# The q, k, v projection of a differential attention as three products of split operands, inside the pipelined attention

## Chip, cores and metric

The kernel runs on one core of one Trainium2 chip. The metric is the device time of one execution in microseconds (us); lower is better. A difference of about 0.2% is what a measurement of this kernel can tell from no change.

## What is computed

A hybrid diffusion backbone of two layers takes one step: 128 context tokens and 1024 latent tokens of width 1024 pass through layer 0 (differential attention) and layer 1 (a pooling mixer), each followed by a mixture of 16 experts. All data are float32. The part that is changed is the first half of layer 0:

```python
hp = adaln(xp, norm1_g[l], sp1, cp1)          # context tokens (128, 1024)
hs = adaln(xs, norm1_g[l], ss1, cs1)          # latent tokens (1024, 1024)
q, k, v = jnp.split(h @ w, 3, axis=-1)        # w = attn_wqkv (1024, 3072), 8 heads of 128
s = jnp.einsum('bqhcd,bkhcd->bhcqk', qi, k)   # two maps of 64 per head, after the rotary step
p = jax.nn.softmax(s, axis=-1)
a = p[:, :, 0] - lam * p[:, :, 1]
o = jnp.einsum('bhqk,bkhe->bqhe', a, v)       # latent rows see 1024 latent and 128 cached keys
```

## The kernel before

**Stages.** The program is a row of stages with a barrier between them: `setup_and_norm`, `attention`, `mixer_and_route(0)`, `experts(0)`, and then the same for layer 1. In a stage each of the five engines has its own instruction stream in program order; semaphores join them. No scheduler moves anything: the order written out is the order of issue.

**Setup.** It normalises the nine token tiles of 128 (eight latent, one context), transposes them on TensorE and writes the transposed, modulated activations `hT` (128 partitions x 8 chunks x 1152 tokens), half of the 24 pieces from VectorE (L360), half from ScalarE (L275).

**Attention.** 72 steps k = 9h + n, with 8 heads h and 9 query tiles n (tile 8 is the context tile). The projection runs nine tiles ahead: step k makes the projection of tile k + 9. A prologue projects the nine tiles of head 0. The streams of one step, in their order:
- TensorE: `scores(k)` (L592), `qkv(k+9)` (L554: 8 chunks of 128x128 by 128x384), `turn_a(k-1)` (transposes of the weights, L606), two transposes of rotated q, k, and `times_v(k-1)` (L622). In step n = 8 also `sums` (40 small products, L631).
- VectorE: two row maxima (L795), reciprocal, factor and difference of the two maps (L805, L807, L811), then `rotate(k+9)` (L775, L781, L786).
- ScalarE: two exponentials (L695), three copies of transposed weights (L708), copies of q and k, `values(k+9)` (the copy of v, L669, which waits until L781 of the same tile has run, so that the bank of the projection has been read), `products(h, n)` (L731) in steps n = 0 to 7, and the copy of the result (L717).
- GpSimd: the additions of L538. In the shade of the attention the kernel computes the rest of the modulation vector (10240 numbers from `w_mod`, 1280 per head) without TensorE: for chunk c of the input ScalarE multiplies a tile `wmr` of 128x1280 by SiLU(cond) for both conditions into `prod` (for c = 0 into `acc`), and GpSimd adds `prod` to `acc`. `prod` exists once, so the products of chunk c wait until GpSimd has added those of chunk c - 1, one step earlier.
- SyncE issues the DMAs: tiles of `w_mod` (L489, L490, two buffers), the weights of head h + 2 (L184, three of 512 KB), cache rows and results.

## Time and profile before

| | us |
|---|---|
| median of 3 runs (lowest, highest) | 3681.26 (3679.4, 3681.67) |
| the profiled execution | 3688.61 |
| its span, first to last instruction | 3686.8 |
| the setup ends, the attention issues its first DMA, at | 57.11 |
| the last result of the attention leaves at | 939.33 |
| TensorE: busy in the span, mean granted clock | 3348.8 (91%), 0.941 |
| VectorE, ScalarE, GpSimd: busy in the span | 1480.3, 807.6, 629.1 |

The profile comes from one execution. Its stretch tables give the busy time of each engine and the granted TensorE clock (1.00 is 2.4 GHz, 0.50 is 1.2 GHz); its timeline gives start, duration, line and tiles of each instruction, repeated ones merged (`x16`), and behind them in brackets how long the engine had been idle and who ended that. A TensorE duration has a modelled end, so a piece is measured here from start to start. One float32 product appears as two matmul records. A span on GpSimd is rough.

### The profile page before, as it was taken

To read this page: it belongs to the slowest core of one execution; us is meant where nothing else is said; L and a number is where in the kernel's file an instruction comes from. 1 tells how busy PE (TensorE), PEld (TensorE's weight loads), DVE (VectorE), ACT (ScalarE), POOL (GpSimd) and SP (SyncE) were. 2 spreads that over 40 slices of the span, in tenths; PEclk is the share of its full clock that TensorE was granted. 3 is DMA by queue.
4 is the path that set the end of the run, shared out by engine and by line. 5 is a ranking of instruction groups with operands and counts; after the bars stand their busy time and mean duration, and the time that the engine had idled before them with its cause. 6 is when DMAs were issued, how large, how long until landed. Compare 5 with 4: busy or idle time off the path is not lost. (4 is left out here: it accounts for less than half of the span.)

```text
span 3686.8 us, 57439 instructions
## 1 busy us (share of the span) xinstructions
PE 3348.8 (91%) x23344; PEld 2949.3 (80%) x23344; DVE 1480.3 (40%) x2471; ACT 807.6 (22%) x1794; POOL 629.1 (17%) x526
## 2 busy tenths in 40 slices
PE   7999999997893999999999997274999999999995
PEld 3666666765453999999999997164999999999995
DVE  2455555553356333333333332865333333333332
ACT  2555555565110001001011011220010010110111
POOL 1333333443110000001001001530000010010011
PEclk9999999997895999999999999586999999999997
DMA  5222222122235877877877872156778778778783
GB/s 194 76 77 77 77 75 73 59 67 95 89 113 197 281 261 253 293 257 262 289 251 272 288 242 96 50 197 228 258 253 292 257 263 290 249 272 290 240 276 115
DMA packets 408715, 722.85 MB, mean 196 GB/s; under 512 B 15985, under 2 KB 319762, under 8 KB 408626
## 3 DMA queue, kind: packets, MB, share of 16 engines
q1 hardware_dynamic: 397010, 682.75, 53.5%
q0 software_dynamic: 11616, 38.94, 4.1%
q8 instruction: 53, 0.87, 0.1%
q14 instruction: 36, 0.29, 0.0%
HBM read 673.40 MB, written 48.23 MB: 196 GB/s over the span
## 5 line engine op out<-in xcount | busy, mean ns | idle before, releaser
L1328 PE MATMUL bank<-ex_xT,ring 128*128 128x144 f32 x11264 | 1391.1, 287 | 5.6 <-DVE ex_xT L1404 5.6
L1328 PEld LDWEIGHTS bank<-ex_xT,ring 128*128 128x128 f32 x11264 | 1387.5, 191 | 6.4 <-issue 5.8
L1345 PE MATMUL bank<-ex_hid,ring 128*128 128x144 f32 x5632 | 698.5, 287 | 0.0
L1345 PEld LDWEIGHTS bank<-ex_hid,ring 128*128 128x128 f32 x5632 | 691.6, 190 | 0.9
L538 POOL TENSOR_TENSOR acc<-acc,prod 128x1280 f32<-128x1280 f32 x112 | 321.1, 2889 | 560.7 <-ACT prod L731 560.7
L554 PE MATMUL bank<-wh,hT 128*128 128x384 f32 x1152 | 391.4, 494 | 0.0
L1368 ACT ACTIVATE ex_ge<-bank 128x432 f32<-128x432 f32 (+1 forms) x128 | 64.0, 500 | 1307.7 <-PE bank L1328 1307.7
L1284 POOL DMA_INDIRECT xres_lat<-ex_ye,ex_si x32 | 51.9, 1623 | 1748.3 <-ACT ex_ye L1382 1748.3
L554 PEld LDWEIGHTS bank<-wh,hT 128*128 128x128 f32 x1152 | 214.2, 191 | 165.8 <-issue 32.0
L1418 DVE RECIPROCAL ex_t<-ex_t 128x432 f32<-128x432 f32 (+1 forms) x128 | 336.4, 2628 | 4.5
L1417 DVE TENSOR_SCALAR ex_t<-ex_ge 128x432 f32<-128x432 f32 (+1 forms) x128 | 46.9, 366 | 664.4 <-ACT ex_ge L1368 664.4
L1429 DVE TENSOR_SCALAR ex_yeC<-bank,valC 16x512 f32<-16x512 f32 x64 | 44.7, 734 | 668.1 <-PE bank L1358 668.1
L795 DVE TENSOR_REDUCE nm<-bank 128x1 f32<-128x1152 f32 x144 | 171.8, 1234 | 249.3 <-PE bank L592 249.3
L1376 ACT ACTIVATE ex_yT<-bank,modc 128x128 f32<-128x128 f32 x256 | 95.3, 372 | 767.7 <-PE bank L1345 767.7
L695 ACT ACTIVATE P<-bank,nm 128x1152 f32<-128x1152 f32 x128 | 156.3, 1221 | 135.5 <-DVE nm L795 135.5
L622 PE MATMUL bank<-V,PT 128*128 128x128 f32 x1168 | 173.8, 311 | 8.2 <-ACT PT L708 5.2
L622 PEld LDWEIGHTS bank<-V,PT 128*128 128x128 f32 x1168 | 161.8, 222 | 21.1 <-issue 16.9
L592 PE MATMUL bank<-kT,qT 64*128 64x384 f32 (+1 forms) x800 | 148.5, 502 | 1.8 <-ACT kT L678 1.8
L731 ACT ACTIVATE prod<-wmr,silu 128x1280 f32<-128x1280 f32 x112 | 148.1, 1395 | 0.0
L1423 DVE TENSOR_TENSOR ex_hid<-ex_t,bank 128x432 f32<-128x432 f32 (+1 forms) x128 | 72.5, 567 | 156.6 <-PE bank L1328 156.6
L958 PE MATMUL bank<-wo,mx_oT 128*128 128x512 f32 x288 | 127.2, 600 | 4.0 <-DVE mx_st L1141 2.8
L811 DVE SCALAR_TENSOR_TENSOR P<-P,cneg,P 128x1152 f32<-128x1152 f32 (+1 forms) x72 | 114.4, 1588 | 2.5
(197 smaller groups left out, 2443.6 us busy)
## 6 DMA issues: line engine op xcount, KB each, us to landing
ring<-in_expert_w_gate SPq DMA_DIRECT2D x96, 1536.0 KB, 8.7
ring<-in_expert_w_up SPq DMA_DIRECT2D x96, 1536.0 KB, 12.3
ring<-in_expert_w_down SPq DMA_DIRECT2D x96, 1536.0 KB, 12.4
ring<-in_expert_w_gate SPq DMA_DIRECT2D x32, 1024.0 KB, 6.1
ring<-in_expert_w_up SPq DMA_DIRECT2D x32, 1024.0 KB, 8.6
ring<-in_expert_w_down SPq DMA_DIRECT2D x32, 1024.0 KB, 18.3
wmr<-in_w_mod SPq DMA_DIRECT2D x64, 384.0 KB, 3.7
wmr<-in_w_mod SPq DMA_DIRECT2D x64, 256.0 KB, 3.1
```

The costliest lines, as they stand in the source:

```text
L538: nc.gpsimd.tensor_tensor(acc[:, cond], acc[:, cond], prod[:, cond], ALU.add).then_inc(S["acc_ok"], 1)
L554: last = nc.tensor.matmul(bank[:, qkv_bank(g), 0:3 * VD], hT[:, c, t * P:(t + 1) * P], wh[:, h % 2, c], start=(c == 0), stop=(c == DC - 1))
L592: last[s] = nc.tensor.matmul(bank[:, 3 * s + b, 0:width], qT[s * HD:(s + 1) * HD, h % 2, n * P:(n + 1) * P], kT[s * HD:(s + 1) * HD, h % 2 ...
L622: last = nc.tensor.matmul(bank[:, PV_BANK, 0:VD], PT[:, i * P:(i + 1) * P], V[:, h % 2, j], start=(i == 0), stop=(i == len(tiles) - 1))
L695: nc.scalar.activation(dst[:, 0:KEYS].rearrange("p (b n) -> p b n", b=3), bank[:, 3 * s:3 * s + 3, 0:384], ACT.Exp, bias=nm[:, k % 2, s:s ...
L731: nc.scalar.activation(dst, wm[:, i % 2], ACT.Copy, scale=silu[:, cond, c:c + 1]).then_inc(S["prod_ok"], 1)
L795: nc.vector.tensor_reduce(nm[:, k % 2, s:s + 1], src, AX.XY if n < LAST else AX.X, ALU.max, negate=True).then_inc(mx_done[s], 1)
L811: nc.vector.scalar_tensor_tensor(P0[:, k % 2, 0:kw], P1[:, 0:kw], cneg[:, k % 2:k % 2 + 1], P0[:, k % 2, 0:kw], ALU.mult, ALU.add).then_in ...
L958: last = nc.tensor.matmul(bank[:, b0 + b, :], oT[:, t % 2, c], wo[:, c, b * 512:(b + 1) * 512], start=(c == 0), stop=(c == H - 1))
L1328: last = nc.tensor.matmul(bank[:, banks[j % 2], f * CAP:(f + 1) * CAP], wv[:, c, f * P:(f + 1) * P], xT[:, c], start=(c == 0), stop=(c == ...
L1345: last = nc.tensor.matmul(bank[:, YB[m // 3], (m % 3) * CAP:(m % 3 + 1) * CAP], wv[:, q, m * P:(m + 1) * P], hid[:, f], start=(f == 0), st ...
L1418: step.link(nc.vector.reciprocal(t2[:, 0:n], t1[:, 0:n]))
```

## The change

The projection multiplies split operands. `F32R` is a 4-byte format whose values are rounded to fewer bits of fraction. Of activations and weights a rounded part (`hTh`, `whh`) and the remainder (`hTl`, `whl`) are kept, and each float32 product becomes three: high by high, high by low, low by high.

```diff
+        hTh, wh_at = sb("hTh", [P, DC, N_TOK], persistent_end, F32R)
+        hTl, wh_at = sb("hTl", [P, DC, N_TOK], wh_at, F32R)
+        whl, wh_end = sb("whl", [P, 2, DC, 3 * VD], wh_at, F32R)
+        wraw, _ = sb("wraw", [P, 2, DC, 3 * VD], wh_at)
+        whh, wh_end = sb("whh", [P, 2, DC, 3 * VD], wh_end, F32R)
...
                         for c in range(DC):
-                            last = nc.tensor.matmul(bank[:, qkv_bank(g), 0:3 * VD], hT[:, c, t * P:(t + 1) * P], wh[:, h % 2, c],
-                                                    start=(c == 0), stop=(c == DC - 1))
+                            if t == 0 and c % 2 == 0:
+                                pe.wait_ge(w_lo[h % 2], 4 * (h // 2) + c // 2 + 1)
+                            for i, (x, w) in enumerate(((hTh, whh), (hTh, whl), (hTl, whh))):
+                                last = nc.tensor.matmul(bank[:, qkv_bank(g), 0:3 * VD], x[:, c, t * P:(t + 1) * P], w[:, h % 2, c],
+                                                        start=(c == 0 and i == 0), stop=(c == DC - 1 and i == 2))
```

The weights of head h + 2 are split in steps n = 2 to 5 of head h, a quarter (128x768) in each: `high` on ScalarE between `values` and `products`, `low` on VectorE behind `rotate`. For head 0 all four pieces come at the head of the stage, for head 1 in the prologue.

```diff
+                    def high(h, i):
+                        act.wait_ge(w_in[h % 2], 48 * (h // 2 + 1))
+                        if h >= 2:
+                            act.wait_ge(S["qkv_mm"], TT * (h - 1))
+                        nc.scalar.activation(whh[:, h % 2, 2 * i:2 * i + 2], wraw[:, h % 2, 2 * i:2 * i + 2], ACT.Copy
+                                             ).then_inc(w_hi[h % 2], 1)
...
+                    def low(h, i):
+                        dve.wait_ge(w_hi[h % 2], 4 * (h // 2) + i + 1)
+                        nc.vector.tensor_tensor(whl[:, h % 2, 2 * i:2 * i + 2], wraw[:, h % 2, 2 * i:2 * i + 2],
+                                                whh[:, h % 2, 2 * i:2 * i + 2].bitcast(F32), ALU.subtract).then_inc(w_lo[h % 2], 1)
```

The split operands take space in SBUF, and other tiles shrink: `wmr` and `prod` to 640 columns (`MH`), so that the products of a step come as two units u = 2n and 2n + 1; the result tile `ot` to one buffer; the rotary tables to half. `prod` still exists once, so the products of unit u wait for the additions of unit u - 1, which now stand in the same step.

```diff
+                MH = MW // 2
+                MU = 2 * DC
...
+                    def products(h, u):
+                        i, c = MU * h + u, u // 2
...
+                        elif u > 2:
+                            act.wait_ge(S["acc_ok"], 2 * ((MU - 2) * h + u - 2))
                         for cond in range(2):
-                            dst = acc[:, cond] if c == 0 else prod[:, cond]
+                            dst = acc[:, cond, u % 2 * MH:(u % 2 + 1) * MH] if u < 2 else prod[:, cond]
                             nc.scalar.activation(dst, wm[:, i % 2], ACT.Copy, scale=silu[:, cond, c:c + 1]).then_inc(S["prod_ok"], 1)
...
                         if k < STEPS and n < DC:
-                            products(h, n)
+                            products(h, 2 * n)
+                            products(h, 2 * n + 1)
...
-                        for c in range(1, DC):
-                            pool.wait_ge(S["prod_ok"], 2 * (DC * h + c) + 2)
-                            if c > 1:
-                                pool.wait_ge(S["acc_ok"], 2 * ((DC - 1) * h + c - 1))
+                        for u in range(2, MU):
+                            pool.wait_ge(S["prod_ok"], 2 * (MU * h + u) + 2)
+                            if u > 3:
+                                pool.wait_ge(S["acc_ok"], 2 * ((MU - 2) * h + u - 3))
```

In the setup every piece of the activations goes through a buffer `hfull` (four slots): VectorE writes it from PSUM, ScalarE writes the rounded part, and VectorE (even pieces) or GpSimd (odd pieces) subtracts.

```diff
+                def low_part(eng, ops, n):
...
+                    ops.tensor_tensor(hTl[:, c, cols], hfull[:, n % 4, 0:nt * P], hTh[:, c, cols].bitcast(F32),
+                                      ALU.subtract).then_inc(lo_ok[n % 2], 1)
```

ScalarE, one step of the attention (n = 2 of head 0) before. `P_516` and `P_517` are the two exponentials, `PT` the transposed weights, `ot` the result.

```order
L695 ACTIVATE P_516,ssum<-bank,nm 128x1152
L695 ACTIVATE P_517,ssum<-bank,nm 128x1152
L708 ACTIVATE PT<-bank 128x512 x2
L708 ACTIVATE PT<-bank 128x128
L677 ACTIVATE qT<-bank 128x128
L678 ACTIVATE kT<-bank 128x128
L669 ACTIVATE V<-bank 128x128
L731 ACTIVATE prod<-wmr,silu 128x1280 x2
L717 ACTIVATE ot<-bank,rec 128x128
```

The same step now (line numbers of the changed kernel; `P_635` and `P_636` are the exponentials):

```order
L719 ACTIVATE P_635,ssum<-bank,nm 128x1152
L719 ACTIVATE P_636,ssum<-bank,nm 128x1152
L732 ACTIVATE PT<-bank 128x512 x2
L732 ACTIVATE PT<-bank 128x128
L701 ACTIVATE qT<-bank 128x128
L702 ACTIVATE kT<-bank 128x128
L693 ACTIVATE V<-bank 128x128
L762 ACTIVATE whh<-wraw 128x768
L755 ACTIVATE prod<-wmr,silu 128x640 x4
L741 ACTIVATE ot<-bank,rec 128x128
```

A rounding of 128x768 has come in ahead of the products, and two products of 1280 columns have become two units of two products each. The third of the four waits for GpSimd.

SyncE around the start of head 1 before (the context results, then the next tiles of `w_mod`):

```order
L490 DMA wmr<-in_w_mod 128x768
L184 DMA wh<-in_attn_wqkv 128x8x128 x3
L494 DMA out_new_cache_k<-rotc 128x128
L496 DMA out_new_cache_v<-V 128x128
L482 DMA kc<-in_cache_k 128x128
L483 DMA V<-in_cache_v 128x128
L489 DMA wmr<-in_w_mod 128x512
```

and now:

```order
L514 DMA wmr<-in_w_mod 128x640
L526 DMA heads_lat<-ot 128x8x128
L526 DMA heads_ctx<-ot 128x128
L511 DMA wmr<-in_w_mod 128x512
L512 DMA wmr<-in_w_mod 128x128
L188 DMA wraw<-in_attn_wqkv 128x8x128 x3
L518 DMA out_new_cache_k<-rotc 128x128
L520 DMA out_new_cache_v<-V 128x128
L503 DMA kc<-in_cache_k 128x128
L504 DMA V<-in_cache_v 128x128
L514 DMA wmr<-in_w_mod 128x640
```

The weights of head 3 now stand behind the results of head 0, which are complete only in step n = 0 of head 1, and ahead of the tile of `w_mod` that unit 3 needs in step n = 1.

## Rows read from the trace of the kernel before

**Rows 1.** Stretches: us, busy us per engine (instructions), clock, DMA share, GB/s.

```profile
553.00:645.00 92.00, 91.18 (x467) 63.53 (x466) 47.89 (x72) 51.82 (x103) 35.47 (x13) 0.96 0.24 73
830.00:922.00 92.00, 64.17 (x323) 51.24 (x323) 36.14 (x44) 53.31 (x84) 36.38 (x13) 0.77 0.27 95
```

**Rows 2.** Timeline of one step, 548 to 562 us: start, us, engine, line.

```profile
548.31 5.74 POOL L538 TENSOR_TENSOR acc<-acc,prod 128x1280 f32<-128x1280 f32 x2 [30.95 <-ACT prod L731]
...
549.04 5.43 PE L554 MATMUL bank<-wh,hT 128*128 128x384 f32 x16
...
550.53 1.22 ACT L695 ACTIVATE P<-bank,nm 128x1152 f32<-128x1152 f32 x1 [2.04 <-DVE nm L795]
...
551.80 1.22 ACT L695 ACTIVATE P<-bank,nm 128x1152 f32<-128x1152 f32 x1
...
553.20 0.17 DVE L805 RECIPROCAL rec<-ssum 128x2 f32<-128x2 f32 x1 [1.43 <-issue]
553.40 0.68 DVE L807 SCALAR_TENSOR_TENSOR cneg<-rec,ssum,nlam 128x1 f32<-128x1 f32 x1
...
555.78 0.48 DVE L781 TENSOR_TENSOR m<-bank,stab 128x128 f32<-128x128 f32 x2
...
556.44 0.33 ACT L669 ACTIVATE V<-bank 128x128 f32<-128x128 f32 x1
556.60 2.65 ACT L731 ACTIVATE prod<-wmr,silu 128x1280 f32<-128x1280 f32 x2
...
559.10 0.40 ACT L717 ACTIVATE ot<-bank,rec 128x128 f32<-128x128 f32 x1
...
559.33 2.88 POOL L538 TENSOR_TENSOR acc<-acc,prod 128x1280 f32<-128x1280 f32 x1 [5.27 <-ACT prod L731]
...
561.55 1.22 ACT L695 ACTIVATE P<-bank,nm 128x1152 f32<-128x1152 f32 x1 [2.04 <-DVE nm L795]
```

**Rows 3.** Timeline of the prologue: a tile of the projection, and what follows.

```profile
75.90 5.33 PE L554 MATMUL bank<-wh,hT 128*128 128x384 f32 x16
...
81.06 0.38 PE L566 MATMUL bank<-ident,rot 128*128 128x128 f32 x2
```

**Rows 4.** Groups of GpSimd by shape: busy us, mean ns, idle before, releaser.

```profile
L538 POOL TENSOR_TENSOR acc<-acc,prod 128x1280 f32<-128x1280 f32 x112 | 321.1, 2889 | 560.7 <-ACT prod L731 560.7
...
L1038 POOL TENSOR_TENSOR mx_xt<-mx_xt,mx_gB 128x1024 f32<-128x1024 f32 x9 | 21.2, 2357 | 33.1 <-ACT mx_gB L1047 31.4 <-DMA mx_xt<-xres_lat 1.7
```

**Rows 5.** Groups of VectorE by shape.

```profile
L811 DVE SCALAR_TENSOR_TENSOR P<-P,cneg,P 128x128 f32<-128x128 f32 x8 | 23.6, 2948 | 0.3
...
L1102 DVE TENSOR_TENSOR mx_dg<-ident,mx_pcol 128x512 f32<-128x512 f32 x8 | 5.4, 691 | 7.7 <-PE bank L931 7.7
```

**Rows 6.** Timeline of a step of the last head, which has no projection.

```profile
869.67 1.22 ACT L695 ACTIVATE P<-bank,nm 128x1152 f32<-128x1152 f32 x1 [3.15 <-DVE nm L795]
...
871.13 1.17 PE L606 MATMUL bank<-ident,P 128*128 128x128 f32 x9 [2.88 <-ACT P L695]
...
872.88 3.73 PE L622 MATMUL bank<-V,PT 128*128 128x128 f32 x18 [0.58 <-ACT PT L708]
```

**Rows 7.** Timeline around the last steps of one head.

```profile
502.83 1.22 ACT L695 ACTIVATE P<-bank,nm 128x1152 f32<-128x1152 f32 x1 [2.04 <-DVE nm L795]
...
511.65 0.41 ACT L699 ACTIVATE P<-bank,nm 128x128 f32<-128x128 f32 x1
...
517.42 5.46 PE L631 MATMUL bank<-ones,acc 128*128 128x1 f32 x40
```

**Rows 8.** The weights of a head: issue in the timeline; KB each, median us to landing.

```profile
516.10 2.02 SPq L184 DMA_DIRECT2D wh<-in_attn_wqkv  x3
...
wh<-in_attn_wqkv SPq DMA_DIRECT2D x3, 512.0 KB, 5.3
```

**Rows 9.** Timeline of the setup.

```profile
44.88 4.23 DVE L360 TENSOR_SCALAR hT<-bank,gains,modc 128x512 f32<-128x512 f32 x5 [0.72 <-PE bank L408]
...
50.27 3.83 DVE L360 TENSOR_SCALAR hT<-bank,gains,modc 128x512 f32<-128x512 f32 x7 [1.16 <-PE bank L408]
```

More of the change, by code:

```diff
@@ L309, in _ @@
                         root(t)
+                    for n in range(1, 3 * DC, 2):
+                        low_part(pool, nc.gpsimd, n)
                 @block.vector
@@ L363, in _ @@
[L363 to L368 removed]
+                                                       ).then_inc(mod_ok, 1)
@@ new lines, in _ @@
+                    dve.wait_ge(mod_ok, NT + 2)
+                    n = 0
+                    for g, (t0, nt) in enumerate(((0, 4), (4, 4), (8, 1))):
+                        if g == 1:
+                            dve.wait_ge(s_lam, 64)
+                            dve.wait_ge(ssq_ok, TT)
+                            step.link(nc.vector.tensor_tensor_reduce(sq[:, 0:HD], lrow[:, 0], lrow[:, 1], 1.0, 0.0, ALU.mult,
+                                                                     ALU.add, lsum[:, 0:1]))
+                            nc.vector.tensor_tensor_reduce(sq[:, 0:HD], lrow[:, 2], lrow[:, 3], 1.0, 0.0, ALU.mult, ALU.add,
+                                                           lsum[:, 1:2]).then_inc(ssq_ok, 1)
+                        cond = 1 if t0 == LT else 0
+                        for c in range(DC):
+                            dve.wait_ge(xT_mm, n + 1)
+                            if n >= 4:
+                                dve.wait_ge(lo_ok[n % 2], (n - 4) // 2 + 1)
+                            nc.vector.tensor_scalar(hfull[:, n % 4, 0:nt * P], bank[:, n % 8, 0:nt * P],
+                                                    gains[:, 0, c, cond:cond + 1],
+                                                    modc[:, SHIFT1 * DC + c, cond:cond + 1], ALU.mult, ALU.add
+                                                    ).then_inc(hT_ok, 1)
+                            n += 1
+                            if n >= 2 and n % 2 == 0:
+                                low_part(dve, nc.vector, n - 2)
@@ L450, in attention @@
                 wm_in = [sem(st, f"at_wm_in{i}") for i in range(2)]
-                o_out = [sem(st, f"at_o_out{i}") for i in range(2)]
+                w_hi = [sem(st, f"at_w_hi{i}") for i in range(2)]
+                w_lo = [sem(st, f"at_w_lo{i}") for i in range(2)]
                 block = st.enter_context(nc.Block())
@@ L510, in _ @@
                     for h in range(H):
-                        for c in range(DC):
-                            load_wm(h, c)
-                            if c == 1:
+                        for u in range(MU):
+                            if u == 2 and h:
+                                store_o(h - 1)
+                            load_wm(h, u)
+                            if u == 2:
                                 if h + 2 < H:
@@ L520, in _ @@
                                         load_cache(h + 1)
-                            if c == 3 and h:
-                                store_o(h - 1)
                     sp.wait_ge(S["qkv_mm"], STEPS)
@@ L526, in _ @@
                     sp.wait_ge(S["kv_out"], 32 * H)
-                    for i in range(2):
-                        sp.wait_ge(o_out[i], 32 * H // 2)
+                    sp.wait_ge(S["o_out"], 32 * H)
                 @block.gpsimd
@@ L735, in _ @@
                         values(g)
+                        if 2 <= g < 6:
+                            high(1, g - 2)
                         if g:
@@ L821, in modulation @@
                         last.then_inc(S["modc_done"], 1)
+                    def low(h, i):
+                        dve.wait_ge(w_hi[h % 2], 4 * (h // 2) + i + 1)
+                        nc.vector.tensor_tensor(whl[:, h % 2, 2 * i:2 * i + 2], wraw[:, h % 2, 2 * i:2 * i + 2],
+                                                whh[:, h % 2, 2 * i:2 * i + 2].bitcast(F32), ALU.subtract).then_inc(w_lo[h % 2], 1)
+                    for i in range(4):
+                        low(0, i)
                     dve.wait_ge(S["tab_in"], 32)
@@ L825, in _ @@
                         rotate(g)
+                        if 2 <= g < 6:
+                            low(1, g - 2)
                     for k in range(STEPS):
@@ L832, in _ @@
                             rotate(k + TT)
+                        if 2 <= n < 6 and h + 2 < H:
+                            low(h + 2, n - 2)
                         if n == LAST:
```

122 lines of the change are left out of this document (54 added, 68 removed).

## The prediction

> **What bounds the kernel now.** I read the stretches first [rows 1]. In the attention with projection TensorE is busy for 91.18 of 92 us at a granted clock of 0.96, and VectorE, ScalarE and GpSimd for at most 52: each step is as long as TensorE's own work. In the last head, which has no projection left, TensorE is busy for 64.17 of 92 us at 0.77. Then the timeline of one step [rows 2]. From one first exponential to the next (550.53 to 561.55) it takes 11.02 us, and ScalarE has been idle for 2.04 us before each. This idle time is the point of the case: it is the whole room in which ScalarE may become later before it sets the pace itself. The last head [rows 6] tells how long a step is when no projection fills it: ScalarE waits 3.15 us for the maxima there, and TensorE 2.88 us for the exponential.
>
> **The change, part by part.**
>
> *The products.* Sixteen records of a tile take 5.16 us from the first to the transposes behind them [rows 3]: 0.32 us each for 384 columns, two clock cycles a column at 2.4 GHz. A float32 product is two such records, so four cycles a column in all. No row shows a product in the new format. Its bounds are one cycle a column (0.16 us) and a whole record (0.32 us). The two records at two cycles look like four parts, high and low of the one operand by high and low of the other; operands that hold a rounded part alone leave one of the four, so I take the lower end: 24 x 0.161 = 3.87 us in place of 5.16, 1.29 us less per tile. The Trainium skill, FP8 and Floating Point Precision, section TensorE Precision Notes, says the same of the four passes (high and low by high and low) and names a reduced-precision way of reading 4-byte values; it gives no time, and no run here shows one. By the upper end a tile would take 7.7 us.
>
> *Where this arrives.* In the prologue nothing but TensorE counts: 9 x 1.29 = 11.6 us less. In the steps it arrives only if nothing else takes the step.
>
> *ScalarE's own round.* Before, the products of chunk c waited for additions that had a whole step for their 5.74 us. Now the second unit of a step waits for the additions of the first, in the middle of ScalarE's row, and behind it stand the copy of the result and the next step's exponentials. I add up the round from one first exponential to the next, all on rows 2. First to second exponential: 1.27. From there to the reciprocal on VectorE: 1.40. From the reciprocal to the end of L781: 3.06, of which L807 spends about 0.46 waiting for GpSimd (it takes 0.68 for one column and ends with the additions begun at 548.31); so 2.60 without. The copy of v waits for L781, since the rotation stands behind the difference on VectorE; copies of PT, q and k fit into that wait. Then 0.05 and 0.16 for v. Products: 128 columns take 0.16 from start to start (556.44 to 556.60) and 1280 take 1.25 (559.10 less 556.60, halved); a line through the two gives 0.65 for 640 and 0.77 for 768. First unit 1.30, and 0.15 until the last result stands. 0.08 until GpSimd begins. Two additions of 640: a line through 1024 columns (2.357) and 1280 (2.889) [rows 4] gives 0.23 + 2.07 per thousand, 1.56 each, 3.12 in all; the bounds are half of 2.889 (1.45) and, with a fixed part twice as large, 1.7. 0.08 back, second unit 1.30, copy of the result about 0.30. The sum is 11.8.
>
> To it comes a collision. An addition on GpSimd holds up VectorE where that reads two tiles of SBUF: L811 on 128 columns took 2.95 us in each of the eight context steps [rows 5], when additions were running. The second unit's additions end 3.2 us behind it, the reciprocal comes 0.3 + 1.27 + 1.40 = 3.0 us behind it, so L807 waits some 0.15 us: the round is **12.0 us**. The Trainium skill, GPSIMD Engine Reference, section 1 Specifications, says that GpSimd's SBUF interfaces are shared with VectorE and that two-input instructions contend; the trace agrees, with this 2.95. Without that rule the sum would be 0.15 us per step less.
>
> In steps 2 to 5 the rounding of 768 columns (0.77) stands in the same round: **12.75 us**. The subtractions on VectorE lie behind the rotation, where VectorE waits for maxima anyway; 0 to 0.3 us, taken as 0. The removed projection time, 1.29 us a step, then becomes idle time of TensorE: its work of 11.02 - 1.29 = 9.73 us fits into 12.0.
>
> *Per head.* From steps 1 to 7 there are six rounds: two of 12.0 and four of 12.75 against 11.02, together 2 x 0.98 + 4 x 1.73 = +8.9. From step 7 to the short context step 8 it was 8.82 us (502.83 to 511.65 [rows 7]) and is now a full round of 12.0: +3.2. In step 8 the sums on TensorE wait for the last additions; they began 5.77 us behind the first exponential (517.42) and can now begin when two short additions are over, some 2.9 us behind it: -2.85. Step 0 has no additions (its units write `acc`), so it takes TensorE's gain: -1.29. Together +8.0 per head for heads 0 to 5. Head 6 has no rounding (+5.9 + 0.35 - 1.29 = +5.0). Head 7 has no projection, and ScalarE's 3.15 us of idle time [rows 6] take up the wait: 0. Sum 6 x 8.0 + 5.0 = **+53**.
>
> *The moved DMAs.* The three weight DMAs stood in step 8, where no products wait. Now they are issued behind the results of the last head, in step 0, and the tile for unit 3 stands behind them and eight more issues. At 0.67 us an issue (2.02 for three [rows 8]) it is issued up to 7.4 us behind the result's copy and lands perhaps 4 us later (a weight transfer takes 5.3). ScalarE wants it 10 us behind. I take 1.3 us for each of heads 1 to 5, +6.5, with 0 and 4 us per head as bounds. The other shrunk tiles cost nothing that I can find: the result tile's transfer has a whole round, the tables are read by the same instructions.
>
> *Setup.* All 24 pieces took from 44.88 to 54.10 [rows 9], 9.2 us, on two engines, 0.55 us each for 512 columns (3.83 / 7). Now VectorE writes all of them and subtracts half, GpSimd the other half. A subtraction of 512 columns is 0.69 on VectorE [rows 5] and 0.23 + 1.06 = 1.29 on GpSimd by the line above, and the two exclude each other: 8 pairs x 1.98 = 15.8, four small pairs about 4, 1.5 for the first piece, 21.3 in all: **+12**. Bounds: VectorE alone 17.5 (+8), and writes that overlap nothing, 30 (+20). The first split of weights runs while the first cache rows are loaded, with which TensorE begins; without that cover it would cost four roundings and a subtraction, 4 us.
>
> *Sum.* +53 + 6.5 + 12 - 11.6 = +60. The profiled execution took 3688.61, so 3748.6; it lies 7.35 over the median of 3681.26, so the median becomes **3741 us**, 1.6% more.
>
> **The rivals.**
>
> *The wait finds room, and TensorE stays the bound* (the other side). The additions are the mechanism, at L538 and the wait ahead of the second unit. For it: 2.04 us of idle time, and GpSimd busy for only 35 of 92 us [rows 1]. Against it: the sum above, in which that room is gone. If all of TensorE's gain arrived it would be 72 x 1.29 = 93 less and 12 more: 3600. That needs a round of 9.73, additions of 0.4 us each. The balance of the whole change is zero where 49 rounds lose 60 us less, 0.6 us per addition: at 0.95 us. From there down it is faster. Rows 4 put 640 columns at 1.45 at least. Chance 0.07, with the time between 3600 and 3672.
>
> *About zero:* both errors at once, a shorter round and short additions. 0.04.
>
> *The new format is no faster than a record each.* Then TensorE needs 11.02 + 2.56 = 13.6 us a step and is the bound: 63 x 2.56 + 9 x 2.56 + 12 = +196: 3877. For it: no row shows the format. Against it: the four cycles. Chance 0.06.
>
> *The clock falls.* TensorE would wait some 2.3 us in each round for the exponential, much as the 2.88 us in the last head, where the granted clock is 0.77 and the products with v take 3.73 us. If only these become slower (about 1.5 us), TensorE's round is 11.2 and still under 12.0: nothing. If half of its 9.73 us ran at 1.2 GHz it would be 14.6, 2.6 over ScalarE's round, in 49 rounds +127. Chance 0.05, with 3800 to 3870.
>
> **How the numbers follow.** The forecast has 0.78. Its own bounds: additions at 1.45 (-11), setup +8 (-4), no late tile (-6.5), a round shorter by 0.3 (-15) lead to about 3705; additions at 1.7 (+14), setup +20 (+8), late tiles of 4 us (+13), a round longer by 0.4 (+20) to 3795. That range leaves out the two rivals above and below, 0.18 in all, and the small part near zero, so it holds about 8 in 10. Faster by over 0.2%, which is what a measurement of this kernel can tell from no change: 0.07. Within it: 0.04. Slower: 0.89.
>
> **What would show it.** The matmul records of the projection at 0.16 us from start to start, 24 a tile. ScalarE idle for about 3.3 us between the second and the third product of 640 columns in steps 1 to 7, released by GpSimd. GpSimd's additions of 640 at 1.56. First exponentials 12.0 and 12.75 us apart. TensorE idle ahead of the transposes, and busy for some 75 of 92 us. The setup's last DVE piece at about 66. Wrong: exponentials 9.7 us apart, additions under 1 us, or projection records of 0.32.

## The result: slower by 2.8%, and the profile after

The changed kernel takes **3786.7 us** (median of 4 runs, 3785.44 to 3787.43) against 3681.47 before in the same session: a ratio of 1.0284, 95% interval 1.0271 to 1.0297. The forecast was 3741 in a range of 3705 to 3795, and 0.89 for slower. Direction and mechanism held; the loss is 105 us where I had 60.

The profiled execution took 3787.22 us. Its stretches, with the columns of [rows 1] (TensorE is the first engine, then its weight loads, VectorE, ScalarE, GpSimd, the granted clock, DMA):

```profile
553.00:645.00 92.00, 81.28 (x469) 70.83 (x469) 39.00 (x65) 48.81 (x105) 30.61 (x20) 0.87 0.24 70
...
575.92:584.48 8.56, 8.55 (x40) 8.56 (x41) 0.43 (x2) 0.28 (x1) 0.00 (x0) 0.50 0.00 0
```

In the first stretch TensorE was busy for 91.18 us of 92 before and is busy for 81.28 now: the shorter projection has become idle time. The other row is the stretch of the 40 sums at the end of head 3, and will be needed below: TensorE is busy for all of it, at a granted clock of 0.50.

Step 7 of head 3 now, as in [rows 2] (start, us, engine, line; in brackets the idle time before and who ended it):

```profile
561.00 1.21 ACT L719 ACTIVATE P<-bank,nm 128x1152 f32<-128x1152 f32 x1
562.20 1.21 ACT L719 ACTIVATE P<-bank,nm 128x1152 f32<-128x1152 f32 x1
...
563.59 0.17 DVE L844 RECIPROCAL rec<-ssum 128x2 f32<-128x2 f32 x1 [3.17 <-issue]
...
565.72 0.48 DVE L820 TENSOR_TENSOR m<-bank,stab 128x128 f32<-128x128 f32 x2
566.23 0.28 ACT L693 ACTIVATE V<-bank 128x128 f32<-128x128 f32 x1 [1.25 <-DVE m L820]
...
566.40 1.54 ACT L755 ACTIVATE prod<-wmr,silu 128x640 f32<-128x640 f32 x2
568.02 3.09 POOL L562 TENSOR_TENSOR acc<-acc,prod 128x640 f32<-128x640 f32 x2 [4.02 <-ACT prod L755]
571.21 1.55 ACT L755 ACTIVATE prod<-wmr,silu 128x640 f32<-128x640 f32 x2 [3.26 <-POOL acc L562]
572.66 0.35 ACT L741 ACTIVATE ot<-bank,rec 128x128 f32<-128x128 f32 x1
...
572.91 0.35 ACT L723 ACTIVATE P<-bank,nm 128x128 f32<-128x128 f32 x1
```

From 561.00 to the first exponential of the context step at 572.91 it is 11.91 us; this round was 8.82 before [rows 7], those of steps 1 to 6 were 11.02 and are 11.9, or 12.6 with a rounding. The way from the second exponential over the reciprocal (563.59) and L820 (565.72) to the copy of v (566.23) is the one that I added up. In these rounds ScalarE no longer waits for maxima ahead of the exponential: it starts it right behind the copy of the result. Its idle time is now the 3.26 us between the second and the third product, released by GpSimd. The groups over the whole execution say how much that is:

```profile
L562 POOL TENSOR_TENSOR acc<-acc,prod 128x640 f32<-128x640 f32 x224 | 341.9, 1547 | 610.4 <-ACT prod L755 610.4
L755 ACT ACTIVATE prod<-wmr,silu 128x640 f32<-128x640 f32 x224 | 172.9, 821 | 198.5 <-POOL acc L562 162.0 <-DMA wmr<-in_w_mod 36.5
```

Where the time went, by the first exponentials of the 72 steps and the first record of the projection (us, profiled executions; `forecast` is the term of the prediction):

| part | before | after | difference | forecast |
|---|---|---|---|---|
| setup, up to the first record of the projection | 63.71 | 78.40 | +14.7 | +12 |
| prologue, from there to the first exponential | 54.65 | 46.46 | -8.2 | -11.6 |
| rounds from step 1 to step 8, heads 0 to 6, without the late tile | | | +75.6 | +81.7 |
| late tile, heads 1 to 5 | | | +17.1 | +6.5 |
| step 8 to the next head, 7 times | 136.8 | 135.5 | -1.3 | -20.0 |
| step 0 to step 1, 7 times | 59.8 | 59.9 | 0.0 | -9.0 |
| head 7 | 82.2 | 84.2 | +2.0 | 0 |
| the stages behind the attention | | | -1.4 | 0 |
| sum (spans 3686.8 and 3785.4) | | | +98.6 | +60 |

The medians lie 6.6 us further apart than the spans, since the profiled execution of before lay 7.1 us over the median of 3681.47 and that of after 0.5 over its own.

### The profile page after: what moved, and what is told of

Its sections match the earlier page's. It is cut to its first block and busy times, and to the rows that moved or that the text cites. A ratio compares the mean times of both kernels' runs of the same rounds, so it can differ in the third digit from the quotient of the medians.

```text
span 3785.4 us, 59153 instructions
## 1 busy us (share of the span) xinstructions
PE 3337.2 (88%) x23920; PEld 3071.9 (81%) x23920; DVE 1484.1 (39%) x2527; ACT 861.0 (23%) x1966; POOL 662.1 (17%) x650
## 5 line engine op out<-in xcount | busy, mean ns | idle before, releaser
L562 POOL TENSOR_TENSOR acc<-acc,prod 128x640 f32<-128x640 f32 x224 | 341.9, 1547 | 610.4 <-ACT prod L755 610.4
L755 ACT ACTIVATE prod<-wmr,silu 128x640 f32<-128x640 f32 x224 | 172.9, 821 | 198.5 <-POOL acc L562 162.0
L630 PE MATMUL bank<-ident,P 128*128 128x128 f32 x584 | 93.0, 312 | 123.0 <-ACT P L719 103.6
L578 PE MATMUL bank<-whh,hTh 128*128 128x384 f32 x576 | 201.3, 350 | 0.0
L578 PE MATMUL bank<-whh,hTl 128*128 128x384 f32 x576 | 194.1, 337 | 0.0
L578 PE MATMUL bank<-whl,hTh 128*128 128x384 f32 x576 | 193.9, 337 | 0.0
L630 PEld LDWEIGHTS bank<-ident,P 128*128 128x128 f32 x584 | 76.1, 160 | 142.3 <-issue 142.0
L646 PE MATMUL bank<-V,PT 128*128 128x128 f32 x1168 | 181.4, 320 | 8.5 <-ACT PT L732 4.1
L646 PEld LDWEIGHTS bank<-V,PT 128*128 128x128 f32 x1168 | 171.2, 233 | 19.4 <-issue 16.3
```

Source lines behind the costliest of these rows:

```text
L562: nc.gpsimd.tensor_tensor(part, part, prod[:, cond], ALU.add).then_inc(S["acc_ok"], 1)
L578: last = nc.tensor.matmul(bank[:, qkv_bank(g), 0:3 * VD], x[:, c, t * P:(t + 1) * P], w[:, h % 2, c], start=(c == 0 and i == 0), stop=(c = ...
L630: last = nc.tensor.transpose(bank[:, i, (j - j0) * P:(j - j0 + 1) * P], P0[:, k % 2, j * P:(j + 1) * P], ident[:])
L646: last = nc.tensor.matmul(bank[:, PV_BANK, 0:VD], PT[:, i * P:(i + 1) * P], V[:, h % 2, j], start=(i == 0), stop=(i == len(tiles) - 1))
L755: nc.scalar.activation(dst, wm[:, i % 2], ACT.Copy, scale=silu[:, cond, c:c + 1]).then_inc(S["prod_ok"], 1)
```

## Experiments

All times are medians beside runs of the kernel before on the same chip; that kernel took 3680.6 to 3681.7 us in the median each time, so that kernels of different sessions can be compared. The table gives what the traces say: from one first exponential to the next (mean of heads 1 to 5), the sum of heads 0 to 6, and head 7.

| kernel | median | 0 to 1 | 1 to 2 | rounds 2 to 7 | 7 to 8 | 8 to next | heads 0-6 | head 7 |
|---|---|---|---|---|---|---|---|---|
| before | 3681.5 | 8.58 | 11.01 | 11.01 | 8.82 | 19.64 | 721.0 | 82.2 |
| changed | 3786.7 | 8.60 | 15.30 | 12.47 | 11.90 | 19.31 | 812.5 | 84.2 |
| e1 later unit | 3713.2 | 7.60 | 10.45 | 10.49 | 9.42 | 24.28 | 727.0 | 93.4 |
| e2 tile first | 3767.6 | 8.60 | 12.03 | 12.48 | 11.91 | 19.26 | 797.2 | 82.8 |
| e3 one product | 3765.0 | 8.77 | 15.00 | 12.45 | 11.86 | 19.54 | 814.4 | 83.0 |
| e4 half additions | 3690.1 | 8.60 | 15.21 | 11.09 | 10.51 | 15.26 | 725.6 | 78.7 |
| e5 cut tile alone | 3741.2 | 8.60 | 12.59 | 11.85 | 11.83 | 19.10 | 780.7 | 83.0 |
| e6 two slots | 3687.5 | 8.60 | 15.27 | 10.32 | 9.88 | 19.51 | 722.4 | 77.3 |
| e8 filler | 3774.7 | 8.60 | 15.75 | 12.47 | 11.90 | 17.21 | 801.7 | 82.3 |
| c2 early unit | 3638.7 | 8.34 | 10.44 | 10.45 | 9.42 | 15.13 | 668.6 | 84.1 |
| b2 early unit, float32 | 3682.6 | 8.58 | 11.01 | 11.02 | 9.42 | 18.27 | 716.3 | 82.7 |
| c4 three more edits | 3637.9 | 8.25 | 10.31 | 10.28 | 9.90 | 17.24 | 678.5 | 76.7 |
| c5 without the split | 3630.3 | 8.34 | 10.45 | 10.45 | 9.43 | 15.12 | 668.7 | 76.0 |

### Is it TensorE? One product of three

```diff
-for i, (x, w) in enumerate(((hTh, whh), (hTh, whl), (hTl, whh))):
+for i, (x, w) in enumerate(((hTh, whh),)):
...
```

> Of the three products only that of the rounded parts is made, 8 records a tile instead of 24; the two products with a remainder are left out, all else stays. Theory (ScalarE's row with the wait for GpSimd sets the steps): rounds stay at 11.9 and 12.6; only the prologue gains, 9 tiles x 16 x 0.17 = 25 us; about 3763, and a few us may be given back where TensorE comes cold to the sums. Rival (TensorE's work sets the steps): 72 x 16 x 0.17 = 197 us less, 3590.

3765.0 us, 21.7 less than the changed kernel, 20.4 of it in the prologue; heads 0 to 6 take 814.4 us instead of 812.5.

```profile
553.00:645.00 92.00, 68.62 (x356) 56.39 (x354) 42.34 (x65) 49.56 (x100) 29.11 (x20) 0.78 0.24 69
```

TensorE is busy for 68.62 of 92 us, and the steps are as long as with 81.28. Two thirds of the projection's work can go and no round becomes shorter: TensorE's work does not set the rounds. (Step 8 is another matter: there the sums on TensorE count, as is seen below.)

### Is it GpSimd's additions? Half of each

```diff
-part = acc[:, cond, u % 2 * MH:(u % 2 + 1) * MH]
+part = acc[:, cond, u % 2 * MH:u % 2 * MH + MH // 2]
...
```

> GpSimd adds only the first 320 of the 640 columns of each product; the other half of the sum is left out. Theory: an addition takes 0.23 + 320 x 2.07 per thousand = 0.89 us instead of 1.55, two of them stand in each of 49 rounds: 1.3 us less a round (11.9 becomes 10.6, 12.6 becomes 11.3), 64 us less in all, 3723; the late tile in step 1 keeps its place. Rival (TensorE's work or its clock sets the round): no change, 3780 to 3787.

```profile
L562 POOL TENSOR_TENSOR acc<-acc,prod 128x320 f32<-128x320 f32 x224 | 189.5, 867 | 668.9 <-ACT prod L755 668.9
```

An addition takes 0.87 us, and the rounds fall by 1.38 us (12.47 to 11.09): two additions of 0.68 less. That is the theory. The median is 3690.1, though, 33 us under the forecast. The rest lies in the interval from step 8 to the next head, 19.3 to 15.3, which I had not expected to change (28 us), and in head 7 (78.7 instead of 84.2). In step 8 two things changed at once: the sums begin 1.82 us behind the exponential instead of 3.01, since the last additions are shorter, and TensorE waits 0.92 us ahead of the transposes instead of 2.30 and has sums that are 3.0 us shorter in the mean, at a higher clock. What the filler below shows bears on the second.

### Is it the cut tile? The cut alone, in the kernel before

```diff
-prod, off = sb("prod", [P, 2, MW], off)
+prod, off = sb("prod", [P, 2, MH], off)
...
-products(h, n)
+products(h, 2 * n)
+products(h, 2 * n + 1)
...
```

> The kernel before with one part of the change alone: the tile of products is cut to 640 columns, so that the products of a step come as two units with GpSimd's additions between them. The float32 projection, the weights, the transfers and the setup stay as before. Theory (the cut of that tile is what slows the kernel): rounds of steps 1 to 7 go from 11.02 to 11.9, the one into the context step from 8.8 to 11.9, (6 x 0.87 + 3.1) x 7 heads = 58 us: 3740; up to 20 us more where the sums of a head come at half clock after TensorE's wait. Rival (the rounding and the new products slow it, the cut does not matter, since TensorE needs 11.02 anyway): 3681.

3741.2 us, ratio 1.0160 (1.0144 to 1.0177): rounds of 11.85, and 11.83 into the context step. (From step 1 to 2 it is 12.59: TensorE is still in its long projection there, and ScalarE waits 1.89 us for the transposes.) The wait in the middle of ScalarE's row is there, as long as in the changed kernel:

```profile
584.06 1.55 ACT L734 ACTIVATE prod<-wmr,silu 128x640 f32<-128x640 f32 x2 [3.19 <-POOL acc L540]
```

The cut of `prod` costs 60 us with neither the new format nor a rounding in the kernel. Most of the rest of the 105 can be named by the times of the changed kernel: the rounding makes 24 rounds longer by 0.73 us (18 us), the late tile takes 17, and setup and prologue together 6.5. And its mirror image, a second slot given back to the changed kernel (it lies where `hTl` lay):

```diff
-prod, off = sb("prod", [P, 2, MH], off)
+prod, _ = sb("prod", [P, 2, 2, MH], persistent_end + 4 * DC * N_TOK)
...
-                        elif u > 2:
-                            act.wait_ge(S["acc_ok"], 2 * ((MU - 2) * h + u - 2))
+                        elif u > 3:
+                            act.wait_ge(S["acc_ok"], 2 * ((MU - 2) * h + u - 3))
```

> The changed kernel with a second slot for the products, in the place of the remainder of the activations, so the third product of the projection takes the rounded activations in place of their remainder (the same number of records). ScalarE then waits only for the additions of two units before. Theory: ScalarE's wait inside the row goes, rounds fall to 10.45, where the kernel with the later unit showed TensorE busy from end to end; the late tile in step 1 stays (14.6 to 16), the round into the context step becomes 9.4, from the context step to the next head some 21 since the sums wait for the last additions: about 12 us less in each of 7 heads, 3702. Rival (the floor is TensorE's work without any gaps, 9.73): 35 us less still, 3667. Rival (the rounding on ScalarE and the subtraction on VectorE set the steps): no change, 3780.

3687.5 us, 99 less, with rounds between 8.9 and 11.3 (mean 10.32), and 9.88 in step 6, which has no rounding: near the 9.73 of the rival, so the 10.45 that I took for TensorE's floor is not one. Step 8 came to 19.5 instead of 21 (10 us in seven heads), and head 7 to 77.3 instead of some 84 (7 us): the kernel was 15 us better than I wrote.

### The wait moved away: the later unit

```diff
+                        if k < STEPS and n:
+                            products(h, 2 * n - 1)
                         if k:
                             aT_out(k - 1)
...
-                            products(h, 2 * n + 1)
```

> The second unit of products of a step is moved into the next step, between the second exponential and the copies of the transposed weights; nothing is left out. Theory (ScalarE's row with its wait for GpSimd's two additions sets the round): the wait of 3.3 us in the middle of the row goes, the second unit falls into the time in which ScalarE waits for VectorE ahead of the copy of v (1.25 us idle there now). First exponentials in steps 2 to 7 come about 10.3 us apart instead of 11.9 and 12.6, TensorE's 9.7 being the floor; 7 heads x some 13 us, and the late tile of unit 3 is wanted some 7 us later, so its 17 us go too: about 3787 - 90 - 17 = 3680. Rival (TensorE's work at its lowered clock sets the round, the wait only lies beside it): rounds stay at 12, 3765 to 3787.

3713.2 us where I had 3680. The rounds are 10.45, near the 10.3 of the theory, and the rival's 12 falls. What was missed is behind them. The last unit of a head now comes in step 8, and the sums wait for its additions:

```profile
627.28 8.69 PE L655 MATMUL bank<-ones,acc 128*128 128x1 f32 x40 [4.32 <-POOL acc L562]
635.84 4.00 PE L646 MATMUL bank<-V,PT 128*128 128x128 f32 x18
```

TensorE is idle for 4.32 us, then takes 8.69 for the sums; the interval is 24.3 us instead of 19.3, 35 us in seven heads. Head 7 has no projection in whose time the moved unit could lie, and takes 93.4 instead of 84.2.

### The late tile

```diff
                             load_wm(h, u)
-                            if u == 2:
+                            if u == 3:
                                 if h + 2 < H:
```

> SyncE issues the tile for unit 3 ahead of the weights, the cache rows and the results of k and v, instead of behind them; nothing is left out. Theory (the long interval from step 1 to step 2, 14.7 to 16.0 us in heads 1 to 5, is the late issue of that tile): it becomes 11.9 as in heads 0 and 6, 3.4 us less in each of 5 heads, 17 us: 3770. Rival (the tile is late because its transfer shares the DMA engines with 1.5 MB of weights, wherever it stands): at most 5 us less, 3782 to 3787.

3767.6 us, 19.1 less, 15 of it in heads 0 to 6: the interval from step 1 to 2 is 12.0 instead of 15.3. The transfers run as before; only the order of issue is another. In the changed kernel (SPq is SyncE's queue, as issued):

```profile
600.52 0.35 ACT L741 ACTIVATE ot<-bank,rec 128x128 f32<-128x128 f32 x1
...
603.62 3.02 SPq L188 DMA_DIRECT2D wraw<-in_attn_wqkv  x3
...
606.69 2.16 SPq L518 DMA_DIRECT2D out_new_cache_k<-rotc  x1
...
610.32 0.43 SPq L514 DMA_DIRECT2D wmr<-in_w_mod  x1
...
613.84 1.55 ACT L755 ACTIVATE prod<-wmr,silu 128x640 f32<-128x640 f32 x2 [6.14 <-DMA wmr<-in_w_mod]
```

The tile (L514) is issued 9.8 us behind the copy of the result and wanted at about 610.9, when the additions of unit 2 are over; ScalarE goes on at 613.84, released by the DMA.

### Why step 8 gave nothing: the clock of the sums

```diff
+for c in range(4 if t == LAST and g > TT else 0):
+    for i, (x, w) in enumerate(((hTh, whh), (hTh, whl), (hTl, whh))):
+        nc.tensor.matmul(bank[:, qkv_bank(g), 0:3 * VD], x[:, c, t * P:(t + 1) * P], w[:, h % 2, c],
+                         start=(c == 0 and i == 0), stop=(c == 3 and i == 2))
 for c in range(DC):
```

> The changed kernel with 12 more matmul records ahead of the projection in each context step (the first half of the tile, made twice; what they write is overwritten), 2.07 us of added work where TensorE waits some 2.3 us for the exponential. Theory (the sums behind that wait take 8.34 instead of 5.1 to 6.4 us because the granted clock has fallen in the wait): the sums come back to about 5.5 and the products with v behind them from 4.0 to 2.3 us, so the interval from the context step to the next head falls from 19.3 to about 15 in 7 heads: 30 us less for more work, 3757. Rival (the sums are slow by what they read or by their place, not by the clock): the added records only add, 0 to 2 us a head, 3787 to 3800.

3774.7 us: 12 less for more work, between the two. How long the sums take is given here and below from the start of their first record to the start of the last; a duration in a line is about 0.35 us longer. TensorE at the end of a head, in the changed kernel:

```profile
573.50 1.17 PE L630 MATMUL bank<-ident,P 128*128 128x128 f32 x9 [2.30 <-ACT P L723]
575.92 8.70 PE L655 MATMUL bank<-ones,acc 128*128 128x1 f32 x40 [1.04 <-POOL acc L562]
584.48 4.13 PE L646 MATMUL bank<-V,PT 128*128 128x128 f32 x18
```

and with the filler, in two heads:

```profile
452.04 1.17 PE L634 MATMUL bank<-ident,P 128*128 128x128 f32 x9 [0.22 <-ACT P L727]
454.47 7.95 PE L659 MATMUL bank<-ones,acc 128*128 128x1 f32 x40 [1.04 <-POOL acc L562]
...
568.84 1.18 PE L634 MATMUL bank<-ident,P 128*128 128x128 f32 x9 [0.25 <-ACT P L727]
571.27 5.53 PE L659 MATMUL bank<-ones,acc 128*128 128x1 f32 x40 [1.04 <-POOL acc L562]
```

Their granted clock:

```profile
571.27:576.66 5.39, 5.39 (x41) 5.39 (x41) 0.43 (x2) 0.28 (x1) 0.00 (x0) 0.83 0.00 0
454.47:462.28 7.81, 7.81 (x40) 7.81 (x41) 0.43 (x2) 0.28 (x1) 0.00 (x0) 0.55 0.00 0
```

The idle time ahead of the transposes has gone from 2.30 to 0.25 us. In four of the seven heads (0, 2, 4 and 6) the sums still take 7.2 to 7.8 us, in three 5.0 to 5.4, and the intervals are 18.2 and 16.6. A wait of 1.04 us for the last additions is left in all of them. The products with v stay at 3.5 to 4.1 us, where the theory had 2.3.

So the rival falls: the sums are slow by the clock. In the rows shown, the length of the stretch times the granted clock is the same, 4.3 to 4.5 us (8.56 at 0.50, 5.39 at 0.83, 7.81 at 0.55), and over all heads of all thirteen kernels it is 4.2 to 4.5. What differs is when the clock falls. It does so during the sums of every head or close to them, in the kernel before too, where TensorE is idle for no more than 0.16 us ahead of them in heads 0 to 6:

```profile
517.42:522.74 5.32, 5.32 (x41) 5.32 (x41) 0.42 (x2) 0.95 (x5) 0.00 (x0) 0.84 1.08 288
```

There it falls 3.6 us behind their start (the same head 3). In the changed kernel TensorE has been idle for 2.30 us ahead of the transposes, in three of the seven heads for 1.04 us more, and the clock has fallen before the sums begin or within their first 0.4 us. That filling one of the waits would bring it back in every head was too much; that the idle time is the whole reason is not shown.

### A better order: the early unit

```diff
-                            if u == 2 and h:
-                                store_o(h - 1)
                             load_wm(h, u)
-                            if u == 2:
+                            if u == 3:
+                                if h:
+                                    store_o(h - 1)
...
+                        if k < STEPS and n < DC and h + 1 < H:
+                            products(h, 2 * n)
                         if k:
                             aT_out(k - 1)
...
-                            products(h, 2 * n)
+                            if h + 1 == H:
+                                products(h, 2 * n)
                             products(h, 2 * n + 1)
```

> Nothing is left out. In heads 0 to 6 the first unit of a step is made between the second exponential and the copies of the transposed weights, the second unit stays where it is; so the two units stand half a round apart, and the last one of a head ends in step 7. SyncE issues the tiles of units 2 and 3 ahead of the results of the last head and of the weights. Theory: rounds of 10.45, into the context step 9.4, from there to the next head about 15.3 (the sums find their additions done, and TensorE does not wait ahead of them), 8.6 from step 0 to 1: 96 us a head instead of 110.6 to 118.2, 141 us less in 7 heads: 3646. Rival (TensorE waits somewhere else ahead of the sums and they stay at 8.3 us): 19.3 for that interval, 28 us more: 3674.

**3638.7 us**, ratio to before 0.9884 (0.9867 to 0.9900), 148 us under the changed kernel, with every interval where it was expected. A step of it (timeline of ScalarE and GpSimd):

```profile
428.10 1.23 ACT L719 ACTIVATE P<-bank,nm 128x1152 f32<-128x1152 f32 x1 [0.93 <-DVE nm L837]
...
430.57 1.54 ACT L755 ACTIVATE prod<-wmr,silu 128x640 f32<-128x640 f32 x2
...
432.19 3.54 POOL L562 TENSOR_TENSOR acc<-acc,prod 128x640 f32<-128x640 f32 x2 [2.11 <-ACT prod L755]
...
435.82 1.55 ACT L755 ACTIVATE prod<-wmr,silu 128x640 f32<-128x640 f32 x2 [1.34 <-POOL acc L562]
437.27 0.35 ACT L741 ACTIVATE ot<-bank,rec 128x128 f32<-128x128 f32 x1
437.44 3.08 POOL L562 TENSOR_TENSOR acc<-acc,prod 128x640 f32<-128x640 f32 x2 [1.72 <-ACT prod L755]
438.54 1.22 ACT L719 ACTIVATE P<-bank,nm 128x1152 f32<-128x1152 f32 x1 [0.92 <-DVE nm L837]
```

GpSimd now works twice in a round, and ScalarE's wait is 1.34 us, with 0.92 left ahead of the exponential. The sums follow the transposes without a gap and take 4.4 us:

```profile
492.82 0.38 PE L590 MATMUL bank<-ident,rot 128*128 128x128 f32 x2
493.04 4.71 PE L655 MATMUL bank<-ones,acc 128*128 128x1 f32 x40
```

Is this gain the order's or the format's? The same order in the float32 kernel:

> The kernel before (float32 projection, no splitting) with the cut tile of products and the first unit of a step moved ahead of the copies of the transposed weights in heads 0 to 6; nothing is left out. It tells how much of the gain of the kernel with the early unit belongs to the new format, and how much to the order. Theory (TensorE sets the rounds in both, and the format gives it what its records are shorter): rounds stay at 11.02, 8.9 into the context step, about 16.1 from there to the next head (the 15.1 of the early unit plus 1.0 for the longer tile): 99.5 instead of 102.8 in 7 heads, 23 us less than before: 3659; so some 20 us of the 43 are the format's. Rival (the order gives it all): 3639.

3682.6 us, ratio 1.0005 (0.9996 to 1.0014): no change. Neither theory had that. The rounds stay at 11.02, as I said, but step 8 gave 1.4 us instead of 3.5, and 0.6 of it went back into the interval ahead of it. So the order alone gives nothing, and the 43 us are the format's, once ScalarE leaves TensorE the room: 0.57 us a round (24 in all) and, larger than I had reckoned, 3.15 us in each step 8 (22), less the 5.0 by which its setup and prologue together are longer. Of the 3.15, about 1.55 is that the sums begin earlier (3.30 us behind the exponential instead of 4.85), and about 1.4 that they and the products with v run at a higher clock.

Last, three more edits on top, and then without the first of them:

```diff
                             nc.scalar.activation(PT[:, lo:hi], bank[:, i, 0:hi - lo], ACT.Copy).then_inc(S["PT_ok"], 1)
+                            if i == 0 and between:
+                                between()
...
+                            products(h, 2 * n, (0, 1) if k == 0 else (0,))
                         if k:
-                            aT_out(k - 1)
+                            aT_out(k - 1, (lambda: products(h, 2 * n, (1,))) if early else None)
...
+                prod7, _ = sb("prod7", [P, 2, MH], persistent_end + 4 * DC * N_TOK)
+                slot = lambda h, u: prod7 if h == H - 1 and u % 2 else prod
...
+                        if n % 2:
+                            act.wait_ge(xT_mm, n + 1)
+                            nc.scalar.activation(hfull[:, c, cols], bank[:, n % 8, 0:nt * P], ACT.Identity,
+                                                 bias=modc[:, SHIFT1 * DC + c, cond:cond + 1],
+                                                 scale=gains[:, 0, c, cond:cond + 1]).then_inc(hT_ok[1], 1)
...
-                    for n in range(1, 3 * DC, 2):
+                    for n in range(3, 3 * DC, 4):
                         low_part(pool, nc.gpsimd, n)
```

> The kernel with the early unit and three more edits in different stretches; nothing is left out. (1) The second product of the early unit is made behind the first copy of transposed weights: TensorE waits 0.4 to 0.5 us for that copy in each round, so rounds go from 10.45 to about 10.0, 42 rounds, 19 us less. Rival: the next wait in the row takes it back, 10.45. (2) In head 7 the second unit has a slot of its own in the place of the remainder of the activations, which are no longer read there: 84 becomes about 77, 7 us less. (3) In the setup ScalarE writes the odd pieces from PSUM, GpSimd subtracts only every fourth, and each piece has a buffer of its own: four pieces take 3.4 us of ScalarE instead of 4.2, 4 to 6 us less before the first record of the projection. Together 3608; without (1) 3627.

3637.9 us. Head 7 fell to 76.7, but the rounds only from 10.45 to 10.28, and the interval behind step 8 rose from 15.1 to 17.2, with sums of 5.9 to 6.7 us in six of seven heads. Edit (1) took 7 us off the 42 rounds and lost 18: the 2.1 us of step 8, and 0.48 us in each round into the context step (9.90 instead of 9.42).

> The kernel with the early unit, with edits (2) and (3) of the version before this one (the slot of head 7, the setup) and without its edit (1) (the early unit is whole again); nothing is left out. Theory (edit (1) took 0.18 us off each of 42 rounds and gave it back, and more, in the context step, where the sums took 5.9 to 6.7 us instead of 4.4): rounds are 10.45 again, the interval from the context step to the next head 15.1, head 7 is 77 and the setup about 3 us shorter: 3638.7 - 7.4 - 2.8 = 3628. Rival (the sums became slow through the setup or the slot of head 7): 3638.

**3630.3 us**, ratio to before 0.9862 (0.9846 to 0.9879), the fastest of all: 15.12 in step 8 again, head 7 at 76.0, and 29.1 us from the first piece of the setup to the first record instead of 31.9 with the early unit alone.

## Why the prediction was right, and where it was short

**The products: right.** Records of one projection, from start to start:

```profile
569.12 0.33 PE L578 MATMUL bank<-whl,hTh 128*128 128x384 f32 x1
569.30 0.33 PE L578 MATMUL bank<-whh,hTl 128*128 128x384 f32 x1
569.47 0.33 PE L578 MATMUL bank<-whh,hTh 128*128 128x384 f32 x1
```

0.17 us each, one cycle a column at 2.4 GHz (0.16) and a little. A tile of the prologue with its transposes takes 4.40 us instead of 5.38, 1.0 less where I had 1.29; hence 8.2 in the prologue instead of 11.6. The Trainium skill, FP8 and Floating Point Precision, section TensorE Precision Notes, gives a true float32 product four passes, high and low of both operands. The runs agree: its two records of 0.32 us [rows 3] last about as long as four of these.

**ScalarE's round: right.** 11.89 and 12.62 measured, 12.0 and 12.75 forecast; an addition 1.547 us, 1.56 forecast. The 0.15 us that I added for a collision on VectorE is not there: the instruction (L846 now) takes 0.22 us in this round, as long as where no addition runs; the sum without it is 11.8. The three parts of the proof are e3 (TensorE's work taken away: nothing), e4 (the additions shortened: the rounds follow by the same amount) and e5 (the cut alone: rounds of 11.85).

**Step 8, mis-sized by 18.6 us.** I let the sums begin 2.85 us earlier and counted that as gain. They do begin earlier (575.92 is 3.0 us behind the exponential), but the 40 sums take 8.1 to 8.3 us at a clock of 0.50 to 0.52 instead of 5.1 to 6.4. The two nearly cancel: 2.8 us earlier, and sums and products with v together 2.5 us longer in the mean. I had priced the lower clock only for the products with v and only in the rounds, where it costs nothing; in step 8 TensorE is the path.

**Step 0, mis-sized by 9 us.** I gave it TensorE's gain. It is ScalarE's: the copy of v waits for VectorE, then come four products, 2.98 us in one piece, the copy of the result, and the next exponential without a gap:

```profile
597.47 0.28 ACT L693 ACTIVATE V<-bank 128x128 f32<-128x128 f32 x1 [1.53 <-DVE m L820]
597.64 2.98 ACT L755 ACTIVATE acc<-wmr,silu 128x640 f32<-128x640 f32 x4
...
600.77 1.22 ACT L719 ACTIVATE P<-bank,nm 128x1152 f32<-128x1152 f32 x1
```

It was 8.58 before and is 8.60 now. The kernels that move two of these four products out of the row are the ones that shorten it (7.60 with the later unit, 8.34 with the early one).

**The late tile, mis-sized by 10.6 us.** Mechanism and place were right, e2 shows it. The issues were longer than 0.67 us: three of the weights took 3.02 us and the cache row of k 2.16, so the tile was issued 9.8 us behind the copy in the head shown instead of 7.4. The transfer took 3.5, where I had 4.

**The setup, by 2.7 us, the prologue by 3.4.** The pieces and their remainders took 26 us instead of 21.3. Of these 4.7 us too many 2.7 arrive: the first piece comes 1.4 us later than before, and from the last one to the first record of the projection it is 6.2 us, where it was 9.6.

```profile
46.24 1.53 DVE L380 TENSOR_SCALAR hfull<-bank,gains,modc 128x512 f32<-128x512 f32 x2 [0.72 <-PE bank L426]
49.69 1.13 ACT L281 ACTIVATE hTh<-hfull 128x512 fp32r<-128x512 f32 x2
50.33 0.69 DVE L239 TENSOR_TENSOR hTl<-hfull,hTh 128x512 fp32r<-128x512 f32 x1 [2.56 <-ACT hTh L281]
...
53.06 1.52 DVE L380 TENSOR_SCALAR hfull<-bank,gains,modc 128x512 f32<-128x512 f32 x2
...
55.17 1.52 DVE L380 TENSOR_SCALAR hfull<-bank,gains,modc 128x512 f32<-128x512 f32 x2
```

A pair takes 2.11 us, 1.98 forecast. The first subtraction comes 4.1 us behind the first piece, since ScalarE is still normalising tiles until 49.69; I had 1.5.

**The two medians.** That the profiled execution lay 7.35 us over the median I carried over to the changed kernel. Its own lay 0.5 over. This is 6.6 of the 45 us.

**The rivals.** TensorE does not stay the bound, the format is not a record each, and the clock does not fall in the rounds so far that TensorE sets them (it is 0.95 to 1.00 in the mean of a round, and 0.77 in the one behind the late tile, which at 12.6 us is no longer than the others); but the fourth rival was the one that pointed at the missing 19 us, at another place than I put it.

**The range.** 3786.7 lies 8 us under the upper bound of 3795, and it lies inside partly by luck. The 55 us between forecast and bound were for longer additions, a longer setup, later tiles and longer rounds. Of these only the setup and the tiles came, with 13 us, and the rounds were 6 us shorter than forecast. The rest is from terms for which I had allowed no error: steps 8 and 0 (28 us), the prologue, head 7 and the two medians.

## What to carry to other kernels

A buffer that is cut in two to make room also cuts the time that its consumer has: ask for every halved tile which engine now waits in the middle of its row, and put other work of that engine there. Count what a faster engine gains on the engine that sets the stretch, step by step, since each kind of step here had another bound. And where an engine that is moved off the path comes back on it once a round, as TensorE does for the sums, price its work there at the lower of the two clocks as well as at the higher.

## What the runs showed of the hardware

The granted clock falls during the forty products of one column even without a wait. In the float32 kernel with the early unit TensorE waits for nothing ahead of them, and yet:

```profile
513.68 5.61 PE L632 MATMUL bank<-ones,acc 128*128 128x1 f32 x40
519.15 4.19 PE L623 MATMUL bank<-V,PT 128*128 128x128 f32 x18
```

The products with v behind them take 4.19 us, 2.25 in other steps, and in the stretch from 517 to 523 us the granted clock is 0.50 with TensorE busy for all of it:

```profile
517.00:523.00 6.00, 6.00 (x29) 6.00 (x29) 0.24 (x2) 0.00 (x0) 0.00 (x0) 0.50 0.48 128
```

Why the clock falls there, and why it stays up longer in the early unit with the new format (lines of 4.71 for the sums, 3.70 for the products with v), no run here tells.

An addition that is running on GpSimd holds up a subtraction of two SBUF tiles that begins beside it on VectorE. The subtraction of 128x768 took 0.96 us in the mean in the changed kernel, where no addition ran beside it. With the early unit the mean is 1.73: 8 of the 32 ran alone and took 0.96 again, and the 24 that began during an addition took 1.99, of which 1.0 to 1.2 us passed before that addition had ended. The addition itself went from 1.55 to 1.66 in the mean. The Trainium skill, GPSIMD Engine Reference, section 1 Specifications, names this contention for instructions with two SBUF inputs; the runs agree, and here the price is 1.0 us a subtraction. It lay in VectorE's spare time.
